# A two-layer hybrid encoder on one core: routing constants loaded in the mixers, small loads and key products moved in the second mixer

## The chip, the cores and the metric

The kernel runs on one core of a Trainium2 chip, as one program with one launch. The metric is device time in microseconds. The time before is the median of three runs; the profile is of one further execution.

## The reference

One inference step of two layers for 512 prompt rows and 32 rows of a second request, 544 tokens of width 1024 in float32. Layer 0 mixes tokens with gated linear attention and a pooling mixer, layer 1 with multi-head latent attention (MLA) and a gated MLP (gMLP). After each mixer comes a mixture of experts: a token picks one of 4 groups, and in it the two best of 8 experts. Every step is followed by a LayerNorm of `ALPHA * x + f(x)`. What the change touches of it:

```python
def odd_mixer(h, ckv_past, kpe_past, w_in, q_norm_g, w_uq, kv_norm_g, w_uk, w_uv, ...):
    cq, ckv, kpe, u, v = split_cols(h @ w_in, (256, 128, 32, 512, 512))
    q = (rmsnorm(cq, q_norm_g) @ w_uq).reshape(B, L, 8, 64 + 32)
    ckv = rmsnorm(ckv, kv_norm_g)
    ckv_all = concatenate([ckv_past, ckv], axis=1)
    k_nope = einsum('bkr,rhd->bkhd', ckv_all, w_uk)      # the keys
    val = einsum('bkr,rhd->bkhd', ckv_all, w_uv)
    attn = mla_attention(...)
    vn = layernorm(gelu(v), gmlp_norm_g, gmlp_norm_b)
    gated = gelu(u) * spatial_gate(vn, gmlp_ws, gmlp_bs)
    return concatenate([attn, gated], -1) @ w_out, ...

def hier_moe(h, wg, bg, we, be, w1, w3, w2):
    g_logits = x @ wg + bg                               # 4 group logits
    e_logits = x @ we + be                               # 32 expert logits
    gate = softmax(top-2 logits of the chosen group) * softmax(g_logits)[chosen group]
    y = sum over the two experts of gate * (silu(x @ w1[e]) * (x @ w3[e])) @ w2[e]
```

## The kernel before, in words

The work is a line of stages: first mixer, experts of layer 0 (routing, then the loop over experts), second mixer (a first part with projections, then attention), experts of layer 1, the last combination. A stage (`Stage`, L115) owns its tiles and semaphores, and at its end all engines meet in a barrier (L133). Within a stage each engine has its own stream of instructions, and semaphores join them. Tokens are held in five tiles (`ROWS`, L19): four of 128 rows for the prompt, one of 32 for the second request. Loads and stores are DMAs issued by the stream of an engine: SP issues most, ScalarE (ACT) the small ones at the head of a mixer, GpSimd (POOL) the gathers and scatters. What stands in front of a DMA in its engine's stream is done first, and an issue can itself take several microseconds.

**Routing** (`moe`, L1590 to L1824). The router's logits of the tiles are made at the end of a mixer by `Logits` (L268): transposes, copies, products with the router weights, which `Logits.load` (L279) brings on SP's queue. Only the last tile's logits are made in the routing stage. At its head SP issues the two biases (L1641, L1642) and the table of routing constants (L1643), all counted on `w_in`, and then the weights of experts 2 to 4 (L1644, by L257 and L260, 3 MB each); those of experts 0 and 1 are loaded in the mixer. VectorE clears two tiles (L1709, L1710), waits for `w_in` at 48 (L1711) and chooses for the first four tiles (`choose`, L1713, first instruction L1718 or L1722) and for the last one. From there one chain, nearly all on VectorE, counts tokens per expert and gives each a slot, up to the list `gidx` (L1808). TensorE waits for `w_in` too (L1666). GpSimd then gathers the rows of experts 0 and 1 (L1655). In the next stage TensorE starts with the transposes of the gathered rows (L1925), and SP waits for both gathers (L1847) before it loads expert 5 and the others, each when a buffer of the six comes free.

**Second mixer, first part** (`odd_mixer`, L897 to L1315). It begins with the combination of layer 0: VectorE sums the experts' rows and normalises (`summed`, L1099), TensorE turns the tile (`turn_z`, L1237, L1245), and ScalarE copies it out with gain and bias by rows (`turned_z`, L1004, L1010), which were loaded by L991 and L992. Then TensorE projects with three column parts of the weights (`project`, L1212, L1227), ScalarE empties them (`evacuate`, L1014). ScalarE's stream begins with 14 loads: the two above, then the gate weights (L993), the rotation table (L994), the latents and keys of the cache (L995, L997, with a wait for a memset), and eight parameters (L1002). TensorE waits for the gate weights and table (`ws_in`, L1254) before it transposes the gate weights (L1256), and then for the eight (`small`, L1258) before its loop over tiles; VectorE waits for them at L1121, GpSimd at L1190. SP's stream loads the expert outputs and the projection weights (L964 to L972).

The loop over tiles (TensorE L1259, ScalarE L1053, VectorE L1150) does for tile t: small transposes of the normalised latents (L1233 to L1235), their copies (L1061, L1062), query product (L1276) and copies (L1069), rotation of the queries on VectorE (L1170), gate product (L1287), transposes of the queries (L1294) and their copies (L1078). The projections of tile t+1 lie between these steps as long as there is a next tile. After the loop the cache's latents are turned, and VectorE copies them and their rotated keys (L1178, L1179, the latter by L1126). Then come the keys (L1301 to L1310): four pairs of heads, each in a part of 512 prompt positions and one of 160 (cache and second request), eight products in four banks; ScalarE copies each out in two halves (L1081 to L1087). Six products with `wuv` give the values (L1315), copied by VectorE (L1182). The barrier follows, and attention starts (L1364). It is in this second part that `R.load` is called on SP (L1349), behind the output weights and the gains of the norm; in the first mixer it is called at L482.

Of the kernel before, what the change touches and what calls it, by code (L numbers as in the profile page):

```python
# [13 lines left out]
P = 128  # L14
DM = 1024
KT = DM // P
# [251 lines left out]
class Logits:  # L268
# [3 lines left out]
    def __init__(self, nc, S, W, order, banks):  # L272
        self.nc, self.S, self.W, self.order, self.banks = nc, S, W, order, banks
        part = S.shared[:, self.FIRST:]
        self.ring = part[:, 0:2 * KT * P].rearrange("p (i k n) -> p i k n", i=2, k=KT)
        self.wr = part[:, 2 * KT * P:2 * KT * P + KT * (NG + NE)].rearrange("p (k n) -> p k n", k=KT)
        self.loaded, self.turned, self.copied, self.ready = (W.sem("logits_" + x) for x in ("loaded", "turned", "copied", "ready"))

    def load(self, sp):  # L279
        layer = self.W.layer  # L280
        sp.dma_start(self.wr[:, :, 0:NG], self.S.d["router_group_w"][layer].rearrange("(k p) n -> p k n", p=P)).then_inc(self.loaded, 16)
        sp.dma_start(self.wr[:, :, NG:], self.S.d["router_expert_w"][layer].rearrange("(k p) n -> p k n", p=P)).then_inc(self.loaded, 16)

# [599 lines left out]
def odd_mixer(nc, S, W):  # L883
# [5 lines left out]
    with Stage(nc, "m1_") as ctx:  # L889
# [7 lines left out]
        with Stage(nc, "m1w_") as wc, ExitStack() as inner:  # L897
# [49 lines left out]
            p_k, a_k, p_val, d_val, d_zero = sem("p_k"), sem("a_k"), sem("p_val"), sem("d_val"), sem("d_zero")  # L947
            dch, ach, gch = Chain(sem("d_chain")), Chain(sem("a_chain")), Chain(sem("g_chain"))
# [36 lines left out]
            def _(act):  # L985
# [7 lines left out]
                act.dma_start(ws[:], D["gmlp_ws"][0].rearrange("g t s -> t g s")).then_inc(ws_in, 16)  # L993
                act.dma_start(C.tile[:], C.source).then_inc(ws_in, 16)  # L994
                act.dma_start(ckvn[:, NT, :], D["cache_mla_ckv"][0, 0]).then_inc(cache_in, 16)  # L995
                act.wait_ge(d_zero, 1)
                act.dma_start(kst[:, NT, MN:QW], D["cache_mla_kpe"][0, 0]).then_inc(cache_in, 16)  # L997
                for dst, src in ((qg, D["mla_q_norm_g"][0:1, :].to_broadcast([P, QR])), (kg, D["mla_kv_norm_g"][0:1, :].to_broadcast([P, P])),
                                 (vg, D["gmlp_norm_g"][0:1, :].to_broadcast([P, MW])), (vb, D["gmlp_norm_b"][0:1, :].to_broadcast([P, MW])),
                                 (wuq, D["mla_w_uq"][0].rearrange("(k p) n -> p k n", p=P)), (wuk, D["mla_w_uk"][0]), (wuv, D["mla_w_uv"][0]),  # L1000
                                 (bs, D["gmlp_bs"])):
                    act.dma_start(dst[:], src).then_inc(small, 16)  # L1002

# [25 lines left out]

                def mean_squares(t):  # L1030
# [16 lines left out]
                turned_z(0)  # L1047
                evacuate(0, 0)
# [4 lines left out]
                for t, n in enumerate(ROWS):  # L1053
                    nxt = t + 1 < NT
                    deviations(t)
                    if nxt:
                        evacuate(t + 1, 0)
                    act.wait_ge(p_small, t + 1)
# [20 lines left out]
                    ins.then_inc(a_qT, 1)  # L1079

                for i in range(8):  # L1081
                    pair, part = i // 2, i % 2
                    keys = slice(0, SEQ) if part == 0 else slice(SEQ, KEYS)
                    width = keys.stop - keys.start
                    act.wait_ge(p_k, i + 1)
                    A.activation(kT[0:MN, 2 * pair, keys], bank[i % 4][0:MN, 0:width], ACT.Copy)
                    A.activation(kT[0:MN, 2 * pair + 1, keys], bank[i % 4][MN:P, 0:width], ACT.Copy).then_inc(a_k, 1)  # L1087
# [122 lines left out]
            def _(pe):  # L1210
# [18 lines left out]

                def small_transposes(slot, rows, latents):  # L1230
# [28 lines left out]
                for t, n in enumerate(ROWS):  # L1259
                    nxt = t + 1 < NT  # L1260
                    if nxt:
                        pe.wait_ge(a_z, t + 2)
                        project(t + 1, 0)
                    pe.wait_ge(d_n, t + 1)
# [24 lines left out]
                    mm.then_inc(p_gate, 1)  # L1289
                    pe.wait_ge(d_rope, t + 1)  # L1290
# [10 lines left out]
                for i in range(8):  # L1301
                    pair, part = i // 2, i % 2
                    keys = slice(0, SEQ) if part == 0 else slice(SEQ, KEYS)
                    if i >= 4:
                        pe.wait_ge(a_k, i - 3)
                    if i == 3:
                        pe.wait_ge(d_val, NT + 2)
                    if i == 2:
                        pe.wait_ge(d_gated, NT)
                    T.matmul(bank[i % 4][:, 0:keys.stop - keys.start], wuk[:, pair * P:(pair + 1) * P], ckvT[:, keys], start=True, stop=True).then_inc(p_k, 1)  # L1310
# [260 lines left out]
def moe(nc, S, W):  # L1571
# [6 lines left out]
    with Stage(nc, L) as ctx:  # L1578
# [11 lines left out]
        with Stage(nc, L) as rc:  # L1590
            rb, rs = rc.sb, rc.sem
            C = Constants(nc, rc, S, "route", L + "const")
            R = W.logits
            SAMPLE, FINAL = R.order.index(4), NT - 1
            bias = rb("r_b", [P, NG + NE])
# [36 lines left out]
            w_in = rs("w_in")  # L1632
# [696 lines left out]
```

## Time and profile before

| | us |
|---|---|
| median of three runs | 1202.36 |
| lowest and highest | 1198.80, 1206.77 |
| the profiled execution, its own time | 1197.32 |
| its span (first to last instruction) | 1195.5 |
| routing, layer 0 and 1 | from 261.95 and 854.33 |
| second mixer, first part | 538.26 to the barrier before 707.61 |

A row of the timeline gives the start in us from the span's start, the time that the instruction (or a run of equal ones, xN) took, engine, line, operation, and the tile written, then the tiles read; in brackets the engine's idle time before it and what ended it. PE is TensorE, DVE VectorE, ACT ScalarE, POOL GpSimd, SP the sync engine; a q behind the name marks the engine's stream of DMA issues, semaphores and registers. Idle time put down to "issue" is time in which the profile shows no wait.

### The profile page before, as it was taken

To read this page: it belongs to the slowest core of one execution; us is meant where nothing else is said; L and a number is where in the kernel's file an instruction comes from. 1 tells how busy PE (TensorE), PEld (TensorE's weight loads), DVE (VectorE), ACT (ScalarE), POOL (GpSimd) and SP (SyncE) were. 2 spreads that over 40 slices of the span, in tenths; PEclk is the share of its full clock that TensorE was granted. 3 is DMA by queue.
4 is the path that set the end of the run, shared out by engine and by line. 5 is a ranking of instruction groups with operands and counts; after the bars stand their busy time and mean duration, and the time that the engine had idled before them with its cause. 6 is when DMAs were issued, how large, how long until landed. Compare 5 with 4: busy or idle time off the path is not lost. (4 is left out here: it accounts for less than half of the span.)

```text
span 1195.5 us, 13163 instructions
## 1 busy us (share of the span) xinstructions
PE 1024.2 (86%) x4358; PEld 490.6 (41%) x4358; DVE 449.5 (38%) x1319; ACT 267.1 (22%) x622; POOL 219.6 (18%) x300
## 2 busy tenths in 40 slices
PE   7999999885999988772999789999669999888867
PEld 4355555463333333221454355554533333323222
DVE  1022237455232222224466354554742223222226
ACT  4121221112221211110333442221131122111110
POOL 0000000001333332222233300000013333323210
PEclk9999999985999999995999879999769999999887
DMA  9600032039999999949300027000499999999743
GB/s 333 253 1 1 1 128 94 3 127 370 411 411 410 411 411 411 410 179 349 120 4 4 6 109 283 18 18 18 150 363 404 409 410 410 412 412 412 266 184 135
DMA packets 84440, 276.73 MB, mean 231 GB/s; under 512 B 19946, under 2 KB 24011, under 8 KB 74848
## 3 DMA queue, kind: packets, MB, share of 16 engines
q1 hardware_dynamic: 67424, 252.99, 53.8%
q0 software_dynamic: 10944, 17.93, 4.1%
q10 hardware_dynamic: 6016, 5.06, 1.4%
q8 instruction: 35, 0.57, 0.2%
q14 instruction: 21, 0.17, 0.0%
HBM read 269.02 MB, written 24.72 MB: 246 GB/s over the span
## 5 line engine op out<-in xcount | busy, mean ns | idle before, releaser
L1936 PE MATMUL bank<-l_more,l_e_xT 128*64 128x512 f32 x640 | 148.4, 607 | 22.1 <-DMA l_more<-in_expert_w 21.9
L1891 POOL DMA_INDIRECT y_rows<-l_e_y,l_e_scur x66 | 68.2, 1034 | 294.6 <-DVE l_e_y L2043 291.1
L2037 DVE COPY l_e_hidT<-bank 128x128 f32<-128x128 f32 x66 | 19.2, 292 | 260.5 <-PE bank L1945 260.5
L745 PE MATMUL bank<-shared,m_xT 128*128 128x512 f32 x256 | 112.7, 595 | 1.5 <-ACT m_xp L553 1.5
L1993 ACT ACTIVATE l_e_up<-bank 64x512 f32<-64x512 f32 x66 | 39.2, 594 | 328.6 <-PE bank L1936 328.6
L1936 PE MATMUL bank<-shared,l_e_xT 128*64 128x512 f32 x416 | 100.2, 629 | 13.0 <-DMA shared<-in_expert_w 13.0
L1936 PEld LDWEIGHTS bank<-l_more,l_e_xT 128*64 128x64 f32 x640 | 45.6, 140 | 121.3 <-issue 85.4
L1925 PE MATMUL bank<-ident,l_e_xg 128*128 128x128 f32 x280 | 70.2, 338 | 28.4 <-DMA l_e_xg<-x_rows,l_e_gcur 15.2
L1227 PE MATMUL bank<-shared 128*128 128x512 f32 (+1 forms) x192 | 81.0, 577 | 11.9 <-ACT shared L1010 11.9
L1954 PE MATMUL bank<-l_more,l_e_hidT 128*64 128x512 f32 x320 | 81.7, 633 | 0.0
L1925 PEld LDWEIGHTS bank<-ident,l_e_xg 128*128 128x128 f32 x280 | 44.9, 206 | 88.6 <-issue 65.0
L1879 POOL DMA_INDIRECT l_e_xg<-x_rows,l_e_gcur x66 | 68.1, 1032 | 54.3 <-POOL l_e_gcur L1876 52.0
L745 PEld LDWEIGHTS bank<-shared,m_xT 128*128 128x128 f32 x256 | 47.6, 190 | 58.0 <-issue 56.2
L2043 DVE COPY l_e_y<-bank 128x512 f32<-128x512 f32 x66 | 45.7, 692 | 51.7 <-PE bank L1954 51.7
L1936 PEld LDWEIGHTS bank<-shared,l_e_xT 128*64 128x64 f32 x416 | 31.2, 147 | 79.9 <-issue 67.3
L1989 ACT ACTIVATE l_e_xT<-bank 128x512 f32<-128x512 f32 x70 | 41.8, 597 | 86.3 <-PE bank L1925 86.2
L1405 PE MATMUL bank<-m1a_wo,shared 128*128 128x512 f32 x128 | 60.1, 614 | 0.0
L392 PE MATMUL bank<-m_wo,m_xT 128*128 128x512 f32 x128 | 57.9, 606 | 1.0 <-ACT m_xT L597 0.8
L1227 PEld LDWEIGHTS bank<-shared 128*128 128x128 f32 x192 | 36.6, 194 | 50.6 <-issue 37.0
L2031 DVE TENSOR_TENSOR l_e_hsum<-bank,l_e_up 64x512 f32<-64x512 f32 x66 | 44.4, 673 | 27.7 <-ACT l_e_up L1993 27.7
L1954 PE MATMUL bank<-shared,l_e_hidT 128*64 128x512 f32 x208 | 51.7, 619 | 0.0
L1648 POOL MEMSET l_e_xg<- 128x1024 f32 x2 | 1.9, 954 | 257.6 <-POOLq L133 257.6
(342 smaller groups left out, 1266.3 us busy)
## 6 DMA issues: line engine op xcount, KB each, us to landing
l_more<-in_expert_w SPq DMA_DIRECT2D x120, 1024.0 KB, 19.9
shared<-in_expert_w SPq DMA_DIRECT2D x78, 1024.0 KB, 19.4
shared<-in_w_in_even SPq DMA_DIRECT2D x4, 2048.0 KB, 21.8
m_wo<-in_w_out_even SPq DMA_DIRECT2D x1, 4096.0 KB, 27.9
x_rows<-x_tok SPq DMA_DIRECT2D x8, 512.0 KB, 2.6
shared<-in_w_in_odd SPq DMA_DIRECT2D x2, 2048.0 KB, 23.6
m1a_wo<-in_w_out_odd SPq DMA_DIRECT2D x1, 4096.0 KB, 13.4
c_y<-y_rows SPq DMA_DIRECT2D x4, 1024.0 KB, 9.4
```

What stands on the lines that cost most here:

```text
L392: mm = T.matmul(bank[0:n, :], catT[:, k, 0:n], wo[:, k, h * HALF:(h + 1) * HALF], start=(k == 4), stop=(k == 3))
L745: mm = T.matmul(bank[c % 2][0:n, :], xT[:, k, t * P:t * P + n], w[c][:, k, :], start=(k == 0), stop=(k == KT - 1))
L1227: mm = T.matmul(bank[i % 2][0:n, 0:FW[c]], xT[:, k, t * P:t * P + n], w[c][:, k, :], start=(k == 0), stop=(k == KT - 1))
L1405: mm = T.matmul(bank[6 + h][0:n, :], catP[:, k, 0:n], wo[:, k, h * HALF:(h + 1) * HALF], start=(k == 4), stop=(k == 3))
L1879: nc.gpsimd.indirect_dma_start(out=xg[:, j, :], out_offset=None, in_=S.x_rows, in_offset=bass.IndirectOffsetOnAxis(ap=gcur[:, j:j + 1].bit ...
L1891: nc.gpsimd.indirect_dma_start(out=S.y_rows, out_offset=bass.IndirectOffsetOnAxis(ap=scur[:, j:j + 1].bitcast(U32), axis=0), in_=ysb[:, j, ...
L1925: mm = nc.tensor.transpose(bank[j][:, q * P:(q + 1) * P], xg[:, j, q:HALF:4], ident)
L1936: mm = nc.tensor.matmul(bank[2 + j][SLOTS * h:SLOTS * (h + 1), :], xTs[:, j, q, SLOTS * h:SLOTS * (h + 1)], W.w13(at)[:, :, h, q, :], star ...
L1954: mm = nc.tensor.matmul(bank[6 + j][SLOTS * h:SLOTS * (h + 1), :], hidT[:, j, f, :], W.w2(at)[:, f, h * HALF:(h + 1) * HALF], start=(f == ...
L1989: nc.scalar.activation(xTs[:, j, :, :].rearrange("p k n -> p (k n)"), bank[j][:], ACT.Copy).then_inc(xT_sb, 1)
L2031: nc.vector.tensor_tensor(hsum[:, j, :], bank[2 + j][0:SLOTS, :], up[:, j, :], ALU.add).then_inc(h_sum, 1)
L2043: nc.vector.tensor_copy(ysb[:, j, :], bank[6 + j][:]).then_inc(y_sb, 1)
```

## The change

The table and biases of the router get a place in `Logits`, in the free end of the shared tile, and `Logits.load` brings them in the mixer, counted on a semaphore of their own. The routing stage loads none of them and waits for that semaphore. In the second mixer ScalarE's stream keeps the first two loads at its head; the other twelve follow the copies of tile 0 (`turned_z(0)`). The products of the 512 prompt positions with the key weights move from the end into the last tile's iteration, two at its head, one behind the query product, one behind the gate product, on banks 1 and 0 in turn; ScalarE's copies follow likewise. The four products of the other 160 positions stay at the end and start after three waits in a row.

```diff
@@ Logits.__init__
+        at = 2 * KT * P + KT * (NG + NE)
+        self.tabled = W.sem("logits_tabled")
+        self.first, self.width = S.places["group route"]
+        self.bias = part[:, at:at + NG + NE]
+        self.table = part[:, at + NG + NE:at + NG + NE + self.width]
@@ Logits.load
         sp.dma_start(self.wr[:, :, NG:], ...).then_inc(self.loaded, 16)
+        sp.dma_start(self.bias[:, 0:NG], self.S.d["router_group_b"]...).then_inc(self.tabled, 16)
+        sp.dma_start(self.bias[:, NG:], self.S.d["router_expert_b"]...).then_inc(self.tabled, 16)
+        sp.dma_start(self.table, self.S.d["constants"][:, self.first:self.first + self.width]).then_inc(self.tabled, 16)
@@ odd_mixer, scalar
                 act.dma_start(fbT[:], ...).then_inc(lnT_w, 16)
-                act.dma_start(ws[:], ...).then_inc(ws_in, 16)
-                act.dma_start(C.tile[:], C.source).then_inc(ws_in, 16)
...
-                    act.dma_start(dst[:], src).then_inc(small, 16)
+                def prompt_keys(pair):
+                    act.wait_ge(p_key, pair + 1)
+                    for h in range(2):
+                        ins = A.activation(kT[0:MN, 2 * pair + h, 0:SEQ], bank[(pair + 1) % 2][MN * h:MN * (h + 1), 0:SEQ], ACT.Copy)
+                    ins.then_inc(a_key, 1)
                 turned_z(0)
+                act.dma_start(ws[:], ...).then_inc(ws_in, 16)
+                act.dma_start(C.tile[:], C.source).then_inc(ws_in, 16)
+                act.dma_start(ckvn[:, NT, :], ...).then_inc(cache_in, 16)
+                act.wait_ge(d_zero, 1)
+                act.dma_start(kst[:, NT, MN:QW], ...).then_inc(cache_in, 16)
+                for dst, src in (...):
+                    act.dma_start(dst[:], src).then_inc(small, 16)
                 evacuate(0, 0)
...
                     deviations(t)
                     if nxt:
                         evacuate(t + 1, 0)
+                    else:
+                        prompt_keys(0)
...
                         evacuate(t + 1, 1)
+                    else:
+                        prompt_keys(1)
...
                         mean_squares(t + 1)
+                    else:
+                        prompt_keys(2)
...
-                for i in range(8):
...
+                prompt_keys(3)
+                for pair in range(4):
+                    act.wait_ge(p_k, pair + 1)
+                    for h in range(2):
+                        ins = A.activation(kT[0:MN, 2 * pair + h, SEQ:KEYS], bank[pair][MN * h:MN * (h + 1), 0:KEYS - SEQ], ACT.Copy)
+                    ins.then_inc(a_k, 1)
@@ odd_mixer, tensor
+                def prompt_keys(pair):
+                    if pair == 0:
+                        pe.wait_ge(in_sb, 3 * (NT - 1))
+                    elif pair == 1:
+                        pe.wait_ge(in_sb, 3 * NT)
+                    else:
+                        pe.wait_ge(a_key, pair - 1)
+                    T.matmul(bank[(pair + 1) % 2][:, 0:SEQ], wuk[:, pair * P:(pair + 1) * P], ckvT[:, 0:SEQ], start=True, stop=True).then_inc(p_key, 1)
...
                         project(t + 1, 0)
+                    else:
+                        prompt_keys(0)
+                        prompt_keys(1)
...
                         project(t + 1, 2)
+                    else:
+                        prompt_keys(2)
...
                     mm.then_inc(p_gate, 1)
+                    if not nxt:
+                        prompt_keys(3)
...
-                for i in range(8):
...
+                pe.wait_ge(d_val, NT + 2)
+                pe.wait_ge(d_gated, NT)
+                pe.wait_ge(a_key, 4)
+                for pair in range(4):
+                    T.matmul(bank[pair][:, 0:KEYS - SEQ], wuk[:, pair * P:(pair + 1) * P], ckvT[:, SEQ:KEYS], start=True, stop=True).then_inc(p_k, 1)
@@ moe
-            C = Constants(nc, rc, S, "route", L + "const")
             R = W.logits
+            C, bias = R.constant, R.bias
@@ moe, sync
-                sp.dma_start(bias[:, 0:NG], ...).then_inc(w_in, 16)
-                sp.dma_start(bias[:, NG:], ...).then_inc(w_in, 16)
-                sp.dma_start(C.tile[:], C.source).then_inc(w_in, 16)
                 W.load_first(sp, range(2, NBUF - 1))
@@ moe, tensor and vector
-                pe.wait_ge(w_in, 48)
+                pe.wait_ge(R.tabled, 48)
-                dve.wait_ge(w_in, 48)
+                dve.wait_ge(R.tabled, 48)
```

## Rows read from the trace of the kernel before

**Rows 1.** The page, part 2: 40 slices of the span, TensorE's busy tenths and DMA's rate

```profile
PE   7999999885999988772999789999669999888867
...
GB/s 333 253 1 1 1 128 94 3 127 370 411 411 410 411 411 411 410 179 349 120 4 4 6 109 283 18 18 18 150 363 404 409 410 410 412 412 412 266 184 135
```

**Rows 2.** Windows: head and end of the mixer's first part, routing of layer 1

```profile
538.26:561.11 22.85, 1.97 (x9) 1.57 (x9) 14.24 (x36) 2.90 (x8) 8.24 (x2) 0.50 1.00 341
677.03:705.40 28.37, 21.14 (x66) 9.92 (x66) 13.01 (x38) 11.39 (x27) 7.14 (x4) 0.76 0.02 4
854.33:883.44 29.11, 9.45 (x74) 8.55 (x75) 17.42 (x106) 5.90 (x11) 3.09 (x4) 0.50 0.88 345
```

The columns: length; busy time and count of PE, PEld (weight loads), DVE, ACT, POOL; granted clock of TensorE; DMA's busy share; GB/s.

**Rows 3.** Timeline, head of the routing stage of layer 1, SP and VectorE

```profile
854.33 0.34 SPq L1641 DMA_DIRECT2D l_r_b<-in_router_group_b  x1
...
855.20 0.42 SPq L1643 DMA_DIRECT2D l_const<-in_constants  x1
...
855.66 0.94 SPq L257 DMA_DIRECT2D l_more<-in_expert_w  x2
...
859.07 0.31 DVE L1722 TENSOR_TENSOR l_r_lg<-bank,l_r_b 128x144 f32<-128x144 f32 x1 [4.25 <-issue]
```

**Rows 4.** Timeline of the gathers; landing of first gathers, then of the loop's

```profile
878.27 1.08 POOL L1655 DMA_INDIRECT l_e_xg<-x_rows,l_gidx  x1 [22.95 <-DVEq L1809]
...
883.44 0.37 SPq L257 DMA_DIRECT2D l_more<-in_expert_w  x1
...
DMA to landing us min/median/max: 3.5/3.6/3.7
...
DMA to landing us min/median/max: 2.1/6.7/7.6
```

**Rows 5.** Windows of 2 us, columns as in rows 2

```profile
576.00:578.00 2.00, 2.00 (x6) 0.89 (x5) 0.00 (x0) 0.60 (x1) 0.00 (x0) 1.00 0.06 25
880.00:882.00 2.00, 0.00 (x0) 0.00 (x0) 0.07 (x2) 0.00 (x0) 0.67 (x1) 0.50 0.92 368
```

**Rows 6.** Timeline of the mixer's head; DMA issues with KB and us to landing

```profile
539.35 3.71 ACTq L993 DMA_DIRECT2D m1p_ws<-in_gmlp_ws  x1
...
548.12 0.56 ACTq L997 DMA_DIRECT2D m1p_kst<-in_cache_mla_kpe  x1
...
550.56 1.97 PE L1245 MATMUL bank<-ident,x_tok 128*128 128x128 f32 x8 [17.73 <-DVE x_tok L1111]
...
557.28 0.76 ACTq L1002 DMA_DIRECT2D m1p_bs<-in_gmlp_bs  x1
...
558.15 2.90 ACT L1010 ACTIVATE shared<-bank,m1p_ffn_bT,m1p_ffn_gT 128x128 f32<-128x128 f32 x8 [26.55 <-issue]
...
561.11 7.47 PE L1227 MATMUL bank<-shared 128*128 128x416 f32 x16 [8.58 <-ACT shared L1010]
...
583.02 0.60 PE L1256 MATMUL bank<-ident,m1p_ws 128*128 128x128 f32 x4
...
m1p_ffn_bT<-in_ln_ffn_b ACTq DMA_DIRECT2D x1, 4.0 KB, 14.9
...
m1p_bs<-in_gmlp_bs ACTq DMA_DIRECT2D x1, 2.0 KB, 20.8
```

**Rows 7.** Timeline of the end of the mixer's first part

```profile
682.23 0.39 PE L1233 MATMUL bank<-ident,m1p_cqn 32*128 32x32 f32 x2 [4.12 <-DVE m1p_ckvn L1158]
...
683.21 4.77 PE L1276 MATMUL bank<-m1p_wuq,m1p_cqT 128*32 128x384 f32 x8 [0.40 <-ACT m1p_ckvT L1062]
...
691.28 0.85 PE L1294 MATMUL bank<-ident,m1p_qr 32*96 32x32 f32 x8 [2.33 <-DVE m1p_qr L1147]
...
693.11 1.22 DVE L1126 COPY m_kT<-bank 32x1024 f32<-32x1024 f32 x1
693.13 7.00 PE L1310 MATMUL bank<-m1p_ckvT,m1p_wuk 128*128 128x512 f32 x16 [0.38 <-DVE m1p_ckvT L1178]
...
695.25 0.59 ACT L1086 ACTIVATE m_kT<-bank 64x512 f32<-64x512 f32 x1 [2.64 <-PE bank L1310]
...
699.97 5.43 PE L1315 MATMUL bank<-m1p_wuv,m1p_ckvT 128*128 128x512 f32 x12
```

More of the change, by code:

```diff
@@ L282, in load, with constant @@
         sp.dma_start(self.wr[:, :, NG:], self.S.d["router_expert_w"][layer].rearrange("(k p) n -> p k n", p=P)).then_inc(self.loaded, 16)
+        sp.dma_start(self.bias[:, 0:NG], self.S.d["router_group_b"][layer:layer + 1, :].to_broadcast([P, NG])).then_inc(self.tabled, 16)
+        sp.dma_start(self.bias[:, NG:], self.S.d["router_expert_b"][layer:layer + 1, :].to_broadcast([P, NE])).then_inc(self.tabled, 16)
+        sp.dma_start(self.table, self.S.d["constants"][:, self.first:self.first + self.width]).then_inc(self.tabled, 16)
+    def constant(self, name):
+        at, width = self.S.places[name]
+        return self.table[:, at:at + width]
     def turn(self, pe, i):
@@ L1047, in _ @@
                 turned_z(0)
+                act.dma_start(ws[:], D["gmlp_ws"][0].rearrange("g t s -> t g s")).then_inc(ws_in, 16)
+                act.dma_start(C.tile[:], C.source).then_inc(ws_in, 16)
+                act.dma_start(ckvn[:, NT, :], D["cache_mla_ckv"][0, 0]).then_inc(cache_in, 16)
+                act.wait_ge(d_zero, 1)
+                act.dma_start(kst[:, NT, MN:QW], D["cache_mla_kpe"][0, 0]).then_inc(cache_in, 16)
+                for dst, src in ((qg, D["mla_q_norm_g"][0:1, :].to_broadcast([P, QR])), (kg, D["mla_kv_norm_g"][0:1, :].to_broadcast([P, P])),
+                                 (vg, D["gmlp_norm_g"][0:1, :].to_broadcast([P, MW])), (vb, D["gmlp_norm_b"][0:1, :].to_broadcast([P, MW])),
+                                 (wuq, D["mla_w_uq"][0].rearrange("(k p) n -> p k n", p=P)), (wuk, D["mla_w_uk"][0]), (wuv, D["mla_w_uv"][0]),
+                                 (bs, D["gmlp_bs"])):
+                    act.dma_start(dst[:], src).then_inc(small, 16)
                 evacuate(0, 0)
@@ L1079, in _ @@
                     ins.then_inc(a_qT, 1)
-                for i in range(8):
[L1082 to L1087, printed above, removed]
+                prompt_keys(3)
[4 more added lines that the diff above has]
+                    ins.then_inc(a_k, 1)
             @block.vector
@@ L1640, in _ @@
             def _(sp):
-                sp.dma_start(bias[:, 0:NG], S.d["router_group_b"][layer:layer + 1, :].to_broadcast([P, NG])).then_inc(w_in, 16)
-                sp.dma_start(bias[:, NG:], S.d["router_expert_b"][layer:layer + 1, :].to_broadcast([P, NE])).then_inc(w_in, 16)
-                sp.dma_start(C.tile[:], C.source).then_inc(w_in, 16)
                 W.load_first(sp, range(2, NBUF - 1))
@@ L1722, in choose @@
                         ins = V.tensor_tensor(lg[:, a:b, :], bank[7 if b < NT else 6][:, a * 36:b * 36].rearrange("p (t n) -> p t n", n=36),
-                                              bias[:].unsqueeze(1).to_broadcast([P, b - a, 36]), ALU.add)
+                                              bias.unsqueeze(1).to_broadcast([P, b - a, 36]), ALU.add)
                     link(ins)
```

20 lines of the change are left out of this document (1 added, 19 removed).

## The prediction, made blind

> **What bounds the kernel now.** The page's 40 slices of 29.9 us, read first, show TensorE at 7 to 9 tenths nearly throughout, and DMA moving some 411 GB/s in the two expert loops, but little in most of the mixers [rows 1]. That doesn't say where an edit pays: the kernel is a line of stages with a barrier of all engines between them, so a stage's time is set by the wait that ends last in it, and a microsecond taken from that wait moves everything behind it. I therefore read the stretches that the diff touches with the view by windows [rows 2], then went through each along the timeline.
>
> Three places in which TensorE has little to do come out. In both routing stages the clock is at half, TensorE is busy for 9.5 us of 29.1, and DMA runs at 0.88. At the head of the second mixer TensorE does 1.97 us of work in 22.85 us while DMA is full. At the end of its first part TensorE works 21.1 of 28.4 us, at a mean clock of 0.76 [rows 2]. In each I looked for what ends the idle time.
>
> - Routing: VectorE has nothing before it but two memsets, stands still 4.25 us and begins to choose at 859.07, though the logits of the first four tiles were ready before the stage. It waits for the three loads that SP issues at the stage's start, the constants last [rows 3]; the first layer's stage runs alike. Everything up to the gather is VectorE's chain. Then the two gathers land, and only then may TensorE begin, and SP issue the next expert's load (883.44) [rows 4].
> - Head of the mixer: TensorE has turned tile 0 by 552.53. ScalarE copies it out only at 558.15, because its own stream holds 12 small loads first, the last issued from 557.28 to 558.04. Its idle time is put down to "issue". TensorE waits 8.58 us and starts to project at 561.11 [rows 6].
> - End of the mixer: the last tile's steps are a chain over engines in which TensorE idles 4.12 and 2.33 us. Behind it stand 7.00 us of key products and 5.43 us of value products, then the barrier [rows 7].
>
> **Part A, routing loads moved into the mixers (twice).** Three issues leave the head of each routing stage. SP's expert loads start at 854.33 in place of 855.66, so 1.33 us earlier [rows 3], and the 296 KB that left the queue (592 columns of 128 rows) are some 0.7 us at that rate: the loads drain some 2.0 us earlier than now (they end close to 882 [rows 5]). VectorE's wait goes whole: it starts 4.2 us earlier, and so would the gathers, at 874.05 in place of 878.27. But then the gathers run fully beside the expert loads, and now only their last two or three us do. Now they land 3.6 us after issue; in the expert loop, where loads run throughout, the median is 6.7 and the longest 7.6 [rows 4]. With 6.7 the second gather (issued 1.38 us after the first, 875.43) would land at 882.1 if the loads went on; they drain near 880.2, and what is left of it then goes freely. I take 881.1, against some 883.3 now: 2.1 us per layer. Bounds: 4.2 us (landing stays at 3.6) and 0.1 us (landing takes 7.6, the second gather then at 883.0); not below nothing, since nothing joins the stage. What is late next is the gather itself. The gain isn't lost in the expert loop: from the gathers on the loop is bound by its loads (some 411 GB/s in its slices [rows 1]), and it starts as much earlier. Sum 4.2 us for two layers.
>
> In the mixers the three loads are queued on SP behind the router weights and before experts 0 and 1. That is 1.33 us of issue [rows 3] on a queue whose next customers, the weights of experts 0 and 1, are used behind the gathers [rows 4]; the stores behind come later still. Nothing.
>
> By the Trainium skill (DMA: Bandwidth & Descriptors, "Queues, rings and completion order") each DMA engine goes round its queues packet by packet, so a gather isn't held until the loads have drained. The 6.7 us of the loop [rows 4] bear that out and show that it isn't free either; with its fixed cost of 2.0 us plus bytes over 436 GB/s ("Anatomy of one DMA"), an estimate for two gathers of 256 KB, A would come to the 4.2 us per layer of the first rival.
>
> **Part B, small loads behind tile 0's copies.** ScalarE keeps its first two loads (gain and bias by rows, which the copies need). The second lands 14.9 us after its issue at 538.72, at 553.6 [rows 6]; the ones taken away stood behind it in its queue and don't hasten it. The copies then start at 553.75 instead of 558.15: 4.4 us earlier, and so does TensorE's projection (561.11 to 556.7). The 12 loads, with the wait for a memset that is done long before, are issued from 556.65. ScalarE's next duty is to empty the first projection, which takes 7.5 us at the half clock and so ends near 564.2; it hurts only if that isn't done when the second one ends, near 572. So I have 15 us for 12 issues. In the trace of before all 12 took 18.7 us, the first three 8.7 of it behind the two element-wise loads; the last nine took 9.9, so 1.1 each, in full DMA traffic [rows 6], the first and the last of nine: 13.2 us, done at 569.9. At the shortest of 0.56 each it is 6.7. Covered, if not by much. TensorE then wants all 12 landed behind its gate transposes, now at 583.0, then 578.7 [rows 6]. The bytes of this stretch are the same and DMA is full until it ends near 577 now [rows 5]; it should end there again. SP's own queue gains what ScalarE's gives up. I take 4.4, with bounds of 0.4 (18.7 us of issue, below) and 4.4, and a loss beyond that only by the last rival.
>
> The Trainium skill (DMA: Bandwidth & Descriptors, "Issuing engines are not separate DMA queues") calls the sequencer time of issuing usually small next to the DMA itself. By it B would be near nothing. This trace differs: 18.7 us of ScalarE went into issuing [rows 6].
>
> **Part C, prompt keys between the last tile's steps.** Four of the eight key products (512 columns) leave the tail. A 512-column product is 0.9 us at full clock (5.43 us for six) and 1.6 at half (4.77 us for four of 384) [rows 7]. Two go into the 4.12 us idle before 682.23, one ahead of the last gate product, one after it; these two share the 3.3 us between the end of the query product (687.98) and 691.28, with 1.06 of gate: 2.9 us at full clock, 4.3 at half, so 1 us late at worst. ScalarE takes 8 copies of 0.59 us [rows 7] into gaps of 2.0, 4.9 and 3.3 us that it spends waiting for TensorE; each prompt_keys waits only for a copy two steps back. In the tail the remaining four products (160 columns, 0.28 each at full clock) now also wait, all of them, for the past keys' copy on VectorE (693.11 + 1.22 = 694.33), which only the fourth did; behind that wait only TensorE's own values stand. So 694.35 + 1.1 + 5.43 = 700.9 in place of 705.40: 4.5 us. Bounds: with the clock at half in the tail as now and the transposes 1 us late, 0.8 us; with TensorE kept at full clock over the query product (4.77 to 2.7), 6.6. I take 4.5, because the idle spells that brought the clock down (4.12 and 2.33 us) are the ones being filled.
>
> **The sum.** 4.2 + 4.4 + 4.5 = 13.1 us. The profiled execution took 1197.32 us (span 1195.5, 1.8 around it): 1184.2. It lies 0.42% below the median shown, so on that scale 1189.2.
>
> **Rivals.**
> - Gathers stay at 3.6 us: A is 8.4, the sum 17.3, the time 1185. For it: they did so beside a thinning queue; against: 6.7 in the loop [rows 4]. 0.08.
> - ScalarE's issue takes 18.7 us again: from 556.65 to 575.4, the first emptying then, and TensorE's third projection waits until 576 instead of 572. B is 0.4, the time 1193. Against: the long issues were those behind the two element-wise loads, which have landed by then. 0.11.
> - The key products get in the way: C is 0.8, the time 1193. 0.07.
> - Slower: the 12 loads land late. Now they need 38.7 us from the first issue (539.35) to the last landing (557.28 + 20.8) [rows 6]. If they need that again from 556.65, they are there at 595.4, TensorE waits 11.8 us beyond now's 583.6, and after A and C the kernel is 3.1 us slower, some 1205. It decides from a landing after 592.3. Against: DMA has nothing left near 577 [rows 5]. 0.04.
>
> **How the numbers follow.** The forecast gets 0.70, with its own range of 1185 to 1193. The range of 1183.5 to 1197 takes in the first three rivals and some scatter of the medians, and leaves out the last. A change of under 1% (12 us) can't be told from none here; the forecast lies just past it. Some 0.44 of its 0.70 and the first rival lie beyond: faster 0.52, same 0.46, slower 0.02.
>
> **What would show it.** After: VectorE chooses 0.5 us into each routing stage; the gathers' landing rises towards 6; SP's next load comes some 2 us earlier in the stage. ScalarE's first copies 15.5 us into the mixer, its issue of 12 in under 15 us, no wait of TensorE ahead of the third projection or the gate transposes. From the sample's transposes to the barrier some 4.5 us less. Wrong: a new wait at one of these places, or gains here that the expert loop gives back.

## The result, and the profile after

| | before | after |
|---|---|---|
| median of 11 runs, us | 1200.19 | 1189.33 |
| lowest and highest | 1196.91, 1207.80 | 1187.53, 1198.77 |
| the profiled execution, its own time | 1197.32 | 1190.62 |
| its span | 1195.5 | 1188.8 |

The ratio is 0.9916, with a 95% interval of 0.9894 to 0.9938: some 10 us faster. That is 0.84%, less than the 1% from which on the prediction would have called a change faster, though the whole interval lies below 1. The two profiled spans differ by only 6.7 us, and the stages tell why. The windows of the profile after, over the stretches of [rows 2]: head of the second mixer, end of its first part, routing of layer 1 (columns as there).

```profile
540.45:558.89 18.44, 1.97 (x9) 1.57 (x9) 12.09 (x29) 2.90 (x8) 8.24 (x2) 0.50 0.98 336
674.63:699.87 25.24, 19.88 (x66) 9.28 (x66) 13.42 (x38) 11.04 (x27) 7.15 (x4) 0.86 0.01 3
850.43:877.28 26.85, 9.60 (x74) 8.70 (x75) 17.41 (x106) 5.89 (x11) 3.08 (x4) 0.50 0.92 363
```

They took 22.85, 28.37 and 29.11 us before. TensorE's instructions are the same in number in each. In the first and the third its busy time hardly changed, so the time came out of waits; in the second 1.3 of the 3.1 us are busy time, at a granted clock of 0.86 in place of 0.76. Stage by stage, after against before: first mixer +4.6, routing of layer 0 up to TensorE's first gathered rows -2.2, expert loop -0.3, second mixer up to the last tile -4.6, from there to attention -3.1, attention +1.6, routing of layer 1 -2.3, the rest -0.4.

Two of these can be put down to no edit. The first mixer shows it in its head; TensorE's timeline in the profile after, and in that of a later execution of the same kernel (e4 below):

```profile
15.90 2.04 PE L735 MATMUL bank<-m_xT,m_wg 128*32 128x272 f32 x16 [0.37 <-ACT m_xT L533]
```

```profile
16.06 1.12 PE L735 MATMUL bank<-m_xT,m_wg 128*32 128x272 f32 x16 [0.41 <-ACT m_xT L533]
```

Sixteen equal products took 2.04 us in one execution and 1.12 in the other. I take this for the half clock and the full one, but from the durations alone: for 16 to 20 us the profile gives a granted clock of 1.00 in both. The rows that follow are longer alike until 27 us (the next, two products, 1.11 us in place of 0.64), and 4.5 of the 4.6 us are there. Attention is the other; the windows of the whole stage, before and after:

```profile
707.61:854.33 146.72, 134.58 (x696) 84.70 (x696) 81.49 (x262) 33.89 (x99) 0.00 (x1) 0.97 0.26 96
```

```profile
702.09:850.43 148.34, 139.30 (x696) 87.32 (x696) 81.47 (x262) 33.88 (x99) 0.00 (x1) 0.93 0.26 97
```

The same 696 products are busy for 4.7 us more at a mean granted clock of 0.93 in place of 0.97. Both executions of the whole change show 148.3 us.

**Routing of layer 1 after**, from its timeline and the view of the gathers' line [rows 3, 4]:

```profile
850.43 0.90 SPq L257 DMA_DIRECT2D l_more<-in_expert_w  x2
...
850.94 0.31 DVE L1751 TENSOR_TENSOR l_r_lg<-bank,shared 128x144 f32<-128x144 f32 x1
...
870.15 1.08 POOL L1684 DMA_INDIRECT l_e_xg<-x_rows,l_gidx  x1 [18.72 <-DVEq L1838]
...
876.87 1.99 PE L1954 MATMUL bank<-ident,l_e_xg 128*128 128x128 f32 x8 [8.59 <-DMA l_e_xg<-x_rows,l_gidx]
877.28 0.88 SPq L257 DMA_DIRECT2D l_more<-in_expert_w  x2
...
DMA to landing us min/median/max: 5.4/5.7/6.7
```

VectorE chooses 0.5 us into the stage, 4.2 us sooner than before. The gather is issued 19.7 us into it in place of 23.9, yet TensorE starts only 2.3 us sooner: a gather now takes 5.7 us to land, not 3.6.

**Head of the second mixer after** [rows 6]:

```profile
552.82 1.97 PE L1277 MATMUL bank<-ident,x_tok 128*128 128x128 f32 x8 [17.79 <-DVE x_tok L1134]
...
555.93 0.46 ACT L1012 ACTIVATE shared<-bank,m1p_ffn_bT,m1p_ffn_gT 128x128 f32<-128x128 f32 x1 [22.13 <-DMA m1p_ffn_bT<-in_ln_ffn_b]
556.15 0.38 ACTq L1056 DMA_DIRECT2D m1p_ws<-in_gmlp_ws  x1
...
558.89 7.30 PE L1250 MATMUL bank<-shared 128*128 128x416 f32 x16 [4.09 <-ACT shared L1012]
...
563.80 3.05 ACTq L1065 DMA_DIRECT2D m1p_bs<-in_gmlp_bs  x1
...
580.63 0.60 PE L1288 MATMUL bank<-ident,m1p_ws 128*128 128x128 f32 x4
```

What releases the copies is now the landing of the bias, no longer "issue". The 12 issues take 10.7 us (556.15 to 566.85), and the gate transposes come without a wait, 40.2 us into the mixer in place of 44.8.

**End of the first part after** [rows 7]:

```profile
679.83 0.28 PE L1265 MATMUL bank<-ident,m1p_cqn 32*128 32x32 f32 x2 [2.41 <-DVE m1p_ckvn L1181]
...
680.62 4.46 PE L1311 MATMUL bank<-m1p_wuq,m1p_cqT 128*32 128x384 f32 x8 [0.40 <-ACT m1p_ckvT L1082]
...
685.24 2.34 POOL L1221 TENSOR_TENSOR x_tok<-x_tok,m1p_ffn_b 32x1024 f32<-32x1024 f32 x1
686.00 1.72 DVE L1165 TENSOR_TENSOR m1p_qt<-m1p_qr,m_const 32x128 f32<-32x128 f32 x1 [4.98 <-ACT m1p_qr L1091]
...
691.65 2.47 PE L1344 MATMUL bank<-m1p_ckvT,m1p_wuk 128*128 128x160 f32 x8 [1.82 <-DVE m_kT L1149]
...
693.92 5.95 PE L1349 MATMUL bank<-m1p_wuv,m1p_ckvT 128*128 128x512 f32 x12
```

The idle 4.12 us ahead of the latents' transposes are down to 2.41, and the long key products are gone from the tail. But TensorE now waits 1.82 us ahead of the short ones, which run at the half clock.

### The profile page after: what moved, and what is told of

Same layout as the page of the kernel before. It is cut to its first block and busy times, and to the rows that moved or that the text cites. A ratio compares the mean times of both kernels' runs of the same rounds, so it can differ in the third digit from the quotient of the medians.

```text
span 1188.8 us, 13164 instructions
## 1 busy us (share of the span) xinstructions
PE 1029.4 (87%) x4358; PEld 495.1 (42%) x4358; DVE 449.6 (38%) x1319; ACT 266.8 (22%) x622; POOL 220.0 (19%) x300
## 5 line engine op out<-in xcount | busy, mean ns | idle before, releaser
L1965 PE MATMUL bank<-l_more,l_e_xT 128*64 128x512 f32 x640 | 144.8, 594 | 18.8 <-DMA l_more<-in_expert_w 18.7
L1965 PE MATMUL bank<-shared,l_e_xT 128*64 128x512 f32 x416 | 103.8, 647 | 14.0 <-DMA shared<-in_expert_w 14.0
L1983 PE MATMUL bank<-l_more,l_e_hidT 128*64 128x512 f32 x320 | 79.1, 616 | 0.0
L2072 DVE COPY l_e_y<-bank 128x512 f32<-128x512 f32 x66 | 45.6, 692 | 47.8 <-PE bank L1983 47.8
```

Source lines behind the costliest of these rows:

```text
L1965: mm = nc.tensor.matmul(bank[2 + j][SLOTS * h:SLOTS * (h + 1), :], xTs[:, j, q, SLOTS * h:SLOTS * (h + 1)], W.w13(at)[:, :, h, q, :], star ...
L1983: mm = nc.tensor.matmul(bank[6 + j][SLOTS * h:SLOTS * (h + 1), :], hidT[:, j, f, :], W.w2(at)[:, f, h * HALF:(h + 1) * HALF], start=(f == ...
L2072: nc.vector.tensor_copy(ysb[:, j, :], bank[6 + j][:]).then_inc(y_sb, 1)
```

## Experiments

All versions ran beside the kernel before, and a ratio is to that kernel on the same chip: e1 to e4 ran on one chip, e5 to e8 and e12 on a second, e9 to e11 on a third. The runs of one version scatter by 4 to 15 us, so the parts are read from stretches of the traces, and the medians stand beside them.

**e1 to e4: each part alone, and the whole.**

```diff
e1: before + Logits.load and the routing stage of the change
e2: before + the twelve loads behind turned_z(0)
e3: before + prompt_keys and the four short products at the end
e4: the change
```

> Only the routing loads moved (part A), in both layers. Theory from the two traces: the gathers land when the expert loads drain, and the drain comes only as much earlier as the three loads that left (about 2.0 us), so from the stage's start to TensorE's first transpose of gathered rows 26.5 us in place of 28.7, though the gathers are issued 20.0 us into the stage in place of 24; the loop keeps it; 4.5 us for two layers, ratio 0.996. First rival, the landing follows the issue: 24.4 us from start to first transpose and 8.5 us in all, ratio 0.993. Second rival, the loop gives it back, being bound by its loads: stage 2.2 us shorter, each loop 2.2 longer, ratio 1.000.

> Only the twelve small loads moved behind tile 0's copies (part B). Theory: the copies start when the bias by rows has landed, some 15.5 us into the mixer in place of 19.9; TensorE projects at 18.4 in place of 22.9 and reaches the gate transposes at 40.2 in place of 44.8; 4.5 us, ratio 0.996, kept to the end of the stage. Rival: the loads, later by 17 us, are awaited at the gate transposes or at the wait for the eight parameters; then a gap of TensorE appears there and the ratio is 0.998 to 1.002.

> Only the prompt's key products moved into the last tile (part C). Theory: from the sample's latent transposes to the barrier 22.3 us in place of 25.4, 3.1 us, ratio 0.9975; of the 4.5 that were forecast 1.4 go because TensorE waits 1.8 us ahead of the four short products for VectorE's copy of the cached keys and falls to the half clock there. Rival: the loss against 4.5 was an accident of the clock in the one execution that was profiled; then 20.9 us and ratio 0.996.

> The whole change, on the chip of the three parts. If the parts are independent, its gain is their sum: 4.5, 4.5 and 3.1, 12.1 us, ratio 0.990. If one part hides what another wins (the waits behind one another in the second mixer, B and C), the whole gains less than the sum: 9 us or under, ratio 0.9925.

Measured, in us from the traces:

| | routing start to first transpose, layers 0 and 1 | mixer start to gate transposes | last tile's transposes to attention | median, ratio with interval |
|---|---|---|---|---|
| before | 28.7, 28.8 | 44.8 | 25.4 | |
| e1 (A) | 26.6, 26.4 | 45.6 | 25.7 | 1197.28, 0.9924 (0.9892 to 0.9957) |
| e2 (B) | 29.7, 29.8 | 41.4 | 25.7 | 1199.22, 0.9931 (0.9899 to 0.9963) |
| e3 (C) | 29.8, 29.8 | 45.7 | 22.7 | 1203.52, 0.9981 (0.9953 to 1.0009) |
| e4 (all) | 26.3, 26.5 | 40.0 | 22.3 | 1191.57, 0.9887 (0.9854 to 0.9921) |

Each part shortens its own stage, alone as in the whole. The loop of layer 0 gives nothing back (247.4 us in e1, 247.5 in e4, 247.6 before). In layer 1 the stretch from the first transposes to the last combination scatters too much to tell: 270.4 to 273.0 us with A in the profile after, e1 and e4, 271.4 to 273.3 without it. A is worth rather more than the first pair of traces showed: without it the stage took 29.8 us in two executions. VectorE's timeline of e2 says why (its choice in layer 0):

```profile
268.12 0.18 DVE L1717 TENSOR_TENSOR l_r_lg<-bank,l_r_b 32x36 f32<-32x36 f32 x1 [5.46 <-issue]
```

The wait for the constants is 5.46 us here and was 4.60 at this place before; in layer 1 it is 5.35, and 4.25 in [rows 3]. From the extremes of the table A is 2.1 to 3.5 us per layer, B 3.4 to 5.7, C 2.7 to 3.4. e1's interval leaves out the 0.996 that was expected of A; 3.3 us per layer, e1 against e2 and e3, would be 0.9945, which it takes in. e3's 22.7 us rule out its rival of 20.9. The medians can't test the sum: each carries some 4 us on either side.

**e5: expert 5 loaded in the routing stage too. e6: expert 4 only behind the gathers.**

```diff
 e5, sync of the routing stage and of the loop
-                W.load_first(sp, range(2, NBUF - 1))
+                W.load_first(sp, range(2, NBUF))
...
-                for j in range(2):
-                    sp.wait_ge(xg_in[j], 16)
-                W.load_first(sp, [NBUF - 1])
 e6
-                W.load_first(sp, range(2, NBUF - 1))
+                W.load_first(sp, range(2, NBUF - 2))
...
-                W.load_first(sp, [NBUF - 1])
+                W.load_first(sp, range(NBUF - 2, NBUF))
```

> The whole change, and in both routing stages SP also loads expert 5 (3 MB), in place of waiting for both gathers and loading it in the loop. Theory: a gather's packets come only when the expert loads run dry, so it lands with the drain; 3 MB more put that 7.6 us later (at 411 GB/s), from the stage's start to TensorE's first transpose 34 us in place of 26.5. The loop is bound by its loads, which now run without the pause of some 2 us around the gathers, and gets shorter by as much as the stage gets longer: within 4 us of the whole change, rather below it. Rival: gathers share the DMA engines with the loads packet by packet, as the median of 6.7 us in the loop suggests; then they land at most 7.6 us after their issue at 20.1 and 21.4 us into the stage, TensorE starts 27 to 29 us into it, and the kernel gains the pauses, 2 to 4 us.

> The whole change, but in both routing stages SP loads only experts 2 and 3; expert 4 follows the gathers, with expert 5. The loads drain some 17.6 us into the stage, before the gathers are issued: both theories want them landed 3.6 us after issue and TensorE at 24.4 us in place of 26.5. They part over the loop. If it is bound by its loads, DMA now stands idle 5 us longer per layer and each loop is some 7 us longer: 10 us slower than the whole change in all. If it isn't, 4 us faster.

The gathers' landing, e5 and then e6, from the view of their line:

```profile
DMA to landing us min/median/max: 6.3/6.7/7.0
```

```profile
DMA to landing us min/median/max: 2.7/3.0/3.4
```

My theory of e5 fell, and the rival held as to the landing: with 3 MB more in front TensorE starts 26.7 and 26.5 us into the two stages, not 34. A gather doesn't wait for the drain; it lands 5.3 to 7.0 us after its issue beside running loads (the profile after, e4, e5), with a median of 3.0 in e6, where the loads had drained. The 2 to 4 us that the rival expected for the kernel can't be seen (1190.97, ratio 0.9867, 0.9829 to 0.9905; loops 248.1 and 313.6 us against 247.5 and 312.1 in e4; the second loop is counted to the end of the program). SP's timeline shows where the closed pause went; its next load in e5, for the seventh expert:

```profile
307.01 0.88 SPq L257 DMA_DIRECT2D shared<-in_expert_w  x2
```

That is 35.1 us into the stage: all six buffers are ordered, and it waits for expert 0 to be used. DMA then moves 12 GB/s between 306 and 308. e6 starts TensorE at 24.0 and 23.4 us, 2.3 and 3.1 sooner than e4, but its loops take 255.1 and 317.6 us, 7.6 and 5.5 more; 1199.50, ratio 0.9944 (0.9920 to 0.9967). The loop is bound by its loads, and a pause in them costs more than a quick gather wins.

**e7, e8: the tail.** e7 parts the three waits ahead of the short products; e8 puts the prompt's value products in front.

```diff
 e7, tensor (scalar copies in the same order)
-                pe.wait_ge(d_val, NT + 2)
-                pe.wait_ge(d_gated, NT)
-                pe.wait_ge(a_key, 4)
-                for pair in range(4):
+                for pair in (1, 2, 0, 3):
+                    (pair 1: a_key 3; 2: d_gated NT; 0: a_key 4; 3: d_val NT + 2)
 e8, tensor
+                for i in range(4):
+                    if i == 2:
+                        pe.wait_ge(a_qT, NT)
+                    value(i, i * P, P)
...
                 for pair in range(4):
+                    if pair == 3:
+                        pe.wait_ge(d_val, NT + 2)
...
+                the two other values
```

> The whole change, but each of the four short key products waits for its own bank alone (order of pairs 1, 2, 0, 3), no longer all of them for VectorE's copy of the cached keys. Theory: the 1.8 us in which TensorE waits ahead of them is what brings it to the half clock in the tail; without it the short products start 1.4 us earlier and the value products run at full clock: from the sample's latent transposes to attention 19.3 to 20.5 us in place of 22.3. Rival: the clock's fall has other causes (the spells of 2.4 and 0.7 us before), and only the 1.4 us are won, 20.9; or the copies on VectorE bind, and nothing is won, 22.3.

> The whole change, but the value products of the four prompt tiles, which need nothing of the cache, stand ahead of the four short key products, in the time in which TensorE waits for VectorE. Theory: TensorE has 3.6 us of work behind the cache's transposes, the wait and the half clock go, and from the sample's latent transposes to attention it takes 18.8 to 19.5 us in place of 22.3. Rival: the tail is bound by VectorE, whose copies of cached keys and values follow one another (1.2 and six of 0.9 us), and ends where the version with the waits apart ends, 19.3 to 20.9.

e7 took 20.5 us (1186.11, ratio 0.9846, 0.9803 to 0.9889), e8 18.6 (1188.98, ratio 0.9843, 0.9804 to 0.9882). The tail of e7, TensorE with GpSimd and VectorE:

```profile
677.73 2.77 PE L1311 MATMUL bank<-m1p_wuq,m1p_cqT 128*32 128x384 f32 x8 [0.40 <-ACT m1p_ckvT L1082]
...
682.35 2.47 POOL L1221 TENSOR_TENSOR x_tok<-x_tok,m1p_ffn_b 32x1024 f32<-32x1024 f32 x1
682.55 2.42 DVE L1167 TENSOR_TENSOR m1p_qt<-m1p_qr,m_const 32x128 f32<-32x128 f32 x1
...
687.09 2.50 PE L1349 MATMUL bank<-m1p_ckvT,m1p_wuk 128*128 128x160 f32 x8 [0.42 <-DVE m1p_ckvT L1201]
689.38 5.81 PE L1354 MATMUL bank<-m1p_wuv,m1p_ckvT 128*128 128x512 f32 x12
```

The wait is gone (0.42 in place of 1.82), and the short products start 10.1 us behind the latents' transposes in place of 11.8. But they take 2.50 us as before: the half clock did not come from that wait. So the theory's first half holds and its second doesn't; what is won, 1.8 us, is nearly all the earlier start. In e8 the same products take half as long, with a granted clock of 1.00 from 695.5 to 702 us:

```profile
695.55 3.60 PE L1339 MATMUL bank<-m1p_wuv,m1p_ckvT 128*128 128x512 f32 x8
...
698.99 1.25 PE L1352 MATMUL bank<-m1p_ckvT,m1p_wuk 128*128 128x160 f32 x8
700.08 2.00 PE L1339 MATMUL bank<-m1p_wuv,m1p_ckvT 128*128 128x512 f32 x4
```

In e10 and e11 below the same order took 20.0 and 19.9 us. The first four values took 5.19 us in e10, at a granted clock of 0.67 (windows of e8, then of e10):

```profile
695.50:699.00 3.50, 3.50 (x11) 1.59 (x10) 3.44 (x7) 1.39 (x4) 0.00 (x0) 1.00 0.00 0
```

```profile
682.00:687.00 5.00, 5.00 (x10) 2.21 (x9) 3.75 (x7) 1.34 (x4) 0.00 (x0) 0.67 0.00 0
```

So 2.3 to 3.7 us are won, and the clock makes the difference between them.

**e9: the twelve small loads later still**, behind `evacuate(0, 1)`.

```diff
                 turned_z(0)
-                act.dma_start(ws[:], ...) and the eleven others
                 evacuate(0, 0)
                 turned_z(1)
                 evacuate(0, 1)
+                act.dma_start(ws[:], ...) and the eleven others
```

> The whole change, but the twelve small loads stand three steps later, behind the emptying of tile 0's second projection, 34 us into the mixer in place of 15.7, when DMA has nearly nothing left. It measures the cover of part B. Theory: by then an issue takes 0.5 us and a load lands within 3 to 9 us, so the eight parameters are there 43 to 49 us into the mixer; TensorE, which wants them at 40.8, waits 2 to 8 us and the kernel is as much slower than the whole change. If they land before 41, place hardly matters and B's order has cover to spare.

```profile
577.78 0.92 ACTq L1068 DMA_DIRECT2D m1p_bs<-in_gmlp_bs  x1
...
584.88 7.37 PE L1250 MATMUL bank<-shared 128*128 128x416 f32 x16 [6.21 <-DMA m1p_bs<-in_gmlp_bs]
```

The last load lands 7 us after its issue and TensorE waits 6.21 us for it, as expected; the last tile comes 9.3 us later than in e4, 3 more than the wait. The first projections of tiles 0 and 1 hold these 3: 8.68 us in place of 7.33, and 7.37, at the row above, in place of 5.75. 1200.94, ratio 0.9984 (0.9962 to 1.0006): the place of these loads can undo all that the change won.

**e10 to e12: versions that go further.** e10 is e8 with gain and bias by rows loaded in the first mixer into a 64-byte tile that stays. e11 adds zero products at the head of the kernel. e12 is the whole change with tiles moved in SBUF and nothing else.

```diff
 e10
-                act.dma_start(fgT[:], ...)
-                act.dma_start(fbT[:], ...)
+            act.dma_start(S.turned_gain[:, 0, :], ...)
+            act.dma_start(S.turned_gain[:, 1, :], ...)
 e11 = e10
+            pe.wait_ge(d_zero, 3)
+            idle_products(2)
 e12 = e4
+        S.gates = ctx.enter_context(nc.sbuf_tensor("gates", [P, NT, 2], F32))
+        ctx.enter_context(nc.sbuf_tensor("unused", [P, 16], F32))
         S.x_tok = ...
...
-        S.gates = ctx.enter_context(nc.sbuf_tensor("gates", [P, NT, 2], F32))
```

> The whole change with the prompt's value products ahead of the short key products, and the gain and bias by rows of the second mixer's norm loaded in the first mixer, into a tile that stays. Theory: the copies of tile 0 now wait only for its transposes, which end 14.4 us into the mixer, and not for the bias that lands at 15.4; the 2048 four-byte pieces no longer stand in the way of the first expert rows either, so TensorE projects at 16 to 17 us in place of 18.3, and from the sample's latents to attention it takes 18.6. Some 4 to 5 us below the whole change. Rival: the rows' own landing and VectorE's chain bind, and only the tail's 3.7 us come.

> The version before this in the list, and TensorE multiplies zeros while it waits for its first input (two products of 512 columns from 2.4 us, one between the two halves of the input), whose results nobody reads. In the executions profiled so far the first mixer ended between 262.0 and 272.4 us, and the difference lies in its first 30 us, at the half clock in the long ones. Theory: the clock comes up when TensorE has been busy, and with the zeros it is full from the gate products on in each execution: the first mixer ends at 261 to 263 us and the runs scatter less; 3 to 6 us on the median. Rival: the clock follows something else, or the zeros only delay the input's transposes; the first mixer ends as before or 1 us later.

> The whole change and nothing else, but the gates' tile and an unused one of 64 bytes per partition stand ahead of the token tile, so that the tile of four expert buffers, the shared tile (two expert buffers and the mixers' weights) and the token tile all start at a multiple of 256 bytes of SBUF. In the whole change they start 192, 128 and 128 bytes behind one; in the best version the four buffers stood at a multiple, by accident of the new 64-byte tile, and the two loops took 244 and 306 us in place of 247.5 and 312 at 418 GB/s in place of 411. Theory: the place of a load's target in SBUF sets that. Then with the two shared buffers aligned too the loads run at 420 GB/s or over, and the loops take 244 and 306 or 1 to 2 us less; some 9 us below the whole change. Rival: the best version's other edits did it; then the loops stay at 247.5 and 312 and the rate at 411.

e10 is the fastest: 1176.62, ratio 0.9788 (0.9751 to 0.9826). TensorE projects 17.1 us into the mixer (18.3 in e4), close to the forecast, and the tail wins 2.3 where 3.7 were forecast. But the larger part I had not foreseen: the two loops took 244.1 and 306.2 us, 9.4 less than in e4, with DMA at 418 GB/s. e12 tests the one thing that e10's new tile changed there, the place of everything behind it. Windows inside the two loops of e4, then of e12 (the last column is GB/s):

```profile
300.00:500.00 200.00, 184.72 (x811) 70.83 (x810) 53.68 (x108) 40.23 (x82) 66.52 (x108) 0.97 1.02 410
920.00:1080.00 160.00, 142.49 (x638) 54.02 (x632) 42.86 (x86) 31.69 (x65) 51.75 (x84) 0.99 1.02 411
```

```profile
300.00:500.00 200.00, 182.25 (x826) 69.95 (x824) 54.82 (x110) 42.56 (x84) 65.90 (x107) 1.00 1.02 419
920.00:1080.00 160.00, 148.33 (x654) 56.14 (x650) 42.89 (x86) 31.85 (x65) 54.23 (x88) 0.97 1.02 421
```

The loops of e12 took 242.9 and 304.6 us, 12.1 less than e4's. The chip isn't the reason: e7 and e8, on e12's chip, took 247.5 and 247.3 us for the first loop at 409 to 411 GB/s, and e9, on e10's, 247.6. A DMA packet of 4 KB took 165 ns on average in e4, e7 and e9, 162 in e10 and e12; one of 8 KB took 320 to 321, then 316 and 314. So place alone does it. In the median e12 shows less (1181.00, ratio 0.9850, 0.9816 to 0.9885): by the ratios it is 4 to 8 us below the whole change, where 9 were expected.

e11 is not better than e10 (1178.63, ratio 0.9811, 0.9772 to 0.9850). Its gate products took 1.12 us and its first mixer ended at 262.0 us, as forecast; but e10's took 1.12 too, without the zeros, and ended at 263.5, and e11's runs scatter no less (1172.75 to 1185.19, e10's 1174.25 to 1180.76). The forecast that they would scatter less fell.

## Why the prediction was right, and where it was off

The forecast of 1189.2 us met a median of 1189.33, on the scale of a before that came out 2.2 us lower; by the ratio the gain is 10 us, not 13.1. That the two medians agree to 0.1 us is luck. The prediction leaned towards a gain above 1% (0.52), and it came out below. Point by point:

- **A, 4.2 us.** Right, in its mechanism too. VectorE's wait went, the gathers are issued 4.2 us sooner, and about half is handed back because they now land beside full loads: after 5.4 to 6.7 us, where the sum let the second one land after 5.7. The first rival (landing stays at 3.6) is out. e5 shows the cause to be the running loads and not their end: there they still run at 387 to 395 GB/s while the gathers land after 6.7 us. By the Trainium skill (DMA: Bandwidth & Descriptors, "Queues, rings and completion order") each DMA engine goes round its queues packet by packet; these 6.7 us agree with that. The term was rather small: the constants' wait varies, and A is 2.1 to 3.5 us per layer.
- **B, 4.4 us.** Right: 4.4 at the first projection, 4.6 at the gate transposes (3.4 to 5.7 over the versions). The copies wait for the bias as forecast. The 12 issues took 10.7 us where I allowed 13.2, so the second rival is out; the first emptying of a projection starts just behind them, 0.7 us after the projection's end (566.19), and delays nothing. e9 puts a price on the slower rival: its mechanism is real, and costs 9 us, but the loads would have to be issued some 19 us later than they are.
- **C, 4.5 us.** Right in kind, too large. The term that failed is "694.35 + 1.1 + 5.43": the start was met (0.3 us sooner, counted from the last tile's transposes), but the short products took 2.3 us up to the values and these 5.95, since the clock did not stay up there (0.80 between 691.6 and 700 us); C is 3.1, and the third rival (0.8) is out. I had reckoned that filling the idle spells would keep the clock up; between the latents' transposes and attention the granted clock, the third figure from the end, rose from 0.77 to 0.84, no further. The upper bound, 6.6, could not be met: in e7 the query product did run at the full clock (2.77 us in place of 4.46), but the rotation that follows stood still behind GpSimd, and the transposes of the queries came 8.8 us behind those of the latents, 9.1 in the profile after. The windows before and after:

```profile
682.23:707.61 25.38, 20.06 (x58) 9.09 (x59) 9.85 (x20) 8.77 (x23) 7.14 (x4) 0.77 0.02 4
```

```profile
679.83:702.09 22.26, 17.09 (x55) 7.79 (x55) 10.26 (x20) 7.35 (x21) 7.15 (x4) 0.84 0.02 4
```

- **Not in the sum:** attention's 1.6 us at a lower granted clock. The stage holds no edit but SP's three loads; e1, with these alone, took 147.1 us, so the loads don't explain it. The change as a whole doesn't either: e5 to e8 and e12, which hold all three parts, took 146.3 to 147.2 us there, all on the second chip, and e9 to e11, on the third, 148.0 to 148.4. What sets this clock stays open.

## What to carry to other kernels

A chain that is shortened hands over to the next one that ends there: ask what the earlier DMA will run beside, and price it by a row in which it does. Issues of small loads in front of an engine's first work cost what they take in full DMA traffic, but the same loads put too late cost more, so find both ends of the place. Before a schedule is tuned by single microseconds, look at where the load targets start in SBUF.

## What the runs showed that I had not expected

- **The place of a load's target.** In the whole change the tile of four expert buffers starts 192 bytes behind a multiple of 256, the shared tile 128 behind; in e10 the first stands at a multiple, in e12 both. (These places are worked out from the sizes of the tiles; the traces show no addresses.) The loads run at 411, 418 and 420 GB/s. The Trainium skill (DMA: Bandwidth & Descriptors, "How a descriptor splits into AXI transactions") says that a descriptor which doesn't start at a multiple of 256 bytes has its first transaction start at the boundary below, and that the bytes before its start are fetched, unused, and still cost beats, the steps of the bus. It speaks of bytes that are read, and what moved here is where bytes are written; the direction agrees, and the runs show 2% for it. That 256 is the step that counts is not shown: no other places were tried, nor the best version with both tiles in place.
- **VectorE behind GpSimd.** A rotation step of 32x128 takes 0.27 us, but 1.72 us in the profile after and 2.42 in e7 when it meets GpSimd's sum on the token tile (2.34 and 2.47 us); it ends about when that does. The Trainium skill (SBUF — State Buffer, "SBUF: two separate sides") says that the two share a pair of ports and that one holds it for a whole instruction; these rows agree. It is the middle of the tail's chain, and GpSimd's work there could be moved; that was not tried.
- **The clock of the first 30 us.** The first mixer ended between 262.0 and 272.2 us over the profiled executions. In four of the six that ended after 266 us the gate products, or half of them, took 2.04 us in place of 1.12; in the two others (e6, e12) they took 1.12 but began up to 2.7 us later than in the profile before. The two profiled executions of the whole change differ by 4.1 us, and all of it lies here. That is about as much as one part of this change is worth; whether it is most of the scatter of the other runs isn't shown.
